# Turning the projection's rows on the vector engine, and gathering the sample's cache rows two at a time

### What does this kernel compute?

```python
xn = rmsnorm(h, norm1_w)
q, k, v, q_idx, k_idx, w_idx, z, xbc, dt_raw = project(xn, w_in)   # xn @ w_in, 1024 -> 2380 columns
...
# indexer: every query scores every admissible key and keeps the best 256
s = jnp.einsum('bthd,bsd->bths', q_idx, k_idx).astype(jnp.float32) * (IDX_DIM ** -0.5)
score = jnp.einsum('bths,bth->bts', jax.nn.relu(s), w_idx.astype(jnp.float32)) * (IDX_HEADS ** -0.5)
_, idx = lax.top_k(score, topk)
...
# sample: indexer keys, keys and values come out of a paged cache
kidx_past = pool_kidx[page_table].reshape(b, past, IDX_DIM)
k_sel = jnp.where(sel, pool_k[phys, off].astype(k_new.dtype), gather_rows(k_new, nidx))
v_sel = jnp.where(sel, pool_v[phys, off].astype(v_new.dtype), gather_rows(v_new, nidx))
```

### What does the change do?

In the projection the rows of x are loaded as blocks of 32 rows by 256 columns, one quarter of the columns to each quarter of the partitions, and the rows of the weights are loaded in the order that fits; a 32 by 32 block transpose on VectorE then writes the turned rows directly. The sums of squares come as 16 partial sums, added over the partitions by a small product on TensorE. GpSimd multiplies by the power and by the norm's weight (for the first group VectorE does both). The squares of the next group stand behind chunk index 4 and the normalising before GpSimd's last convolution of the group, the transposes between the token-major rows. Six of the eight bias rows of the first group are computed between its first chunks. In the sample's scoring ScalarE's counts are put between its copies. The gathers of the sample's scoring and attention wait for the one before last: two semaphores for each buffer take turns.

```diff
@@ project
         @block.sync
+            def load_rows(s, src):
+                groups = src.shape[0] // 32
+                for q in range(4):
+                    sp.dma_start(x[32 * q:32 * q + 32, s, 0:256 * groups].rearrange("p (h c) -> p h c", h=groups),
+                                 src[:, 256 * q:256 * q + 256].rearrange("(h i) c -> i h c", i=32)).then_inc(x_in[s], 16)
...
         @block.gpsimd
-            def normalise(g, parts, subs):
+            def normalise(g, subs, groups):
+                powers(g, 4 * (subs - 1) + groups)
+                each = [P, groups, D // 4]
                 for s in range(subs):
-                    pool.tensor_scalar(x[0:parts, s, :], x[0:parts, s, :], rstd[0:parts, s:s + 1], None, ALU.mult).then_inc(normed, 1)
+                    here = x[:, s, 0:256 * groups].rearrange("p (h c) -> p h c", h=groups)
+                    pool.tensor_tensor(here, here, bc(rstd[:, 4 * s:4 * s + groups].unsqueeze(2), each), ALU.mult)
+                    pool.drain()
+                    pool.tensor_tensor(here, here, bc(n1[:].unsqueeze(1), each), ALU.mult).then_inc(normed, 1)
...
             for g in range(NG):
                 for m in range(1, CT, 2):
+                    if m == CT - 1:
+                        normalise(g + 1, GROUP if g + 1 < NG else 1, 4 if g + 1 < NG else 1)
                     conv(g, m)
-                if g + 1 < NG:
-                    normalise(g + 1, P, GROUP)
-            normalise(NG, DEC, 1)
...
         @block.vector
+            def turn(g, s, groups):
+
+                if g:
+                    v.wait_ge(normed, 1 + (g - 1) * GROUP + s + 1)
+                    v.wait_ge(z_done, (g - 1) * GROUP + s + 1)
+                v.transpose(xT[:, :, s * P:s * P + 32 * groups].rearrange("p k (h i) -> p h k i", i=32),
+                            x[:, s, 0:256 * groups].rearrange("p (h k j) -> p h k j", h=groups, j=32)).then_inc(turned, 1)
...
                 for s in range(GROUP):
                     row_out(g * GROUP + s, s, P)
+                    if s and g + 1 < NG:
+                        turn(g + 1, s - 1, 4)
+                    if s == 2 and g + 1 == NG:
+                        turn(NG, 0, 1)
                     if g:
                         steps(h, *steps_rows(g, s))
+                if g + 1 < NG:
+                    turn(g + 1, GROUP - 1, 4)
...
         @block.scalar
+                    if m == 4:
+                        squares(g + 1, GROUP if g + 1 < NG else 1, 4 if g + 1 < NG else 1)
                     if g:
                         steps(h, *steps_beside(g, m))
                 silu(g, CT - 2)
                 silu(g, CT - 1)
-                if g + 1 < NG:
-                    squares(g + 1, P, GROUP)
...
         @block.tensor
-                if g:
-                    for s in range(GROUP):
-                        turn(g * GROUP + s, s, P)
-                pe.wait_ge(xt_ready, (g + 1) * (2 * GROUP) + FREE)
+                pe.wait_ge(turned, (g + 1) * GROUP)
@@ ssd_sample and score_sample
+def gather_keys(pool, kid, view, idx, kid_in, b0, b1):
+
+    for b in range(b0, b1):
+        for m in range(MG):
+            if m >= 2:
+                pool.wait_ge(kid_in[b][m % 2], 16 * (m // 2))
+            elif b > b0:
+                pool.wait_ge(kid_in[b - 1][m], 16 * MG // 2)
+            pool.indirect_dma_start(kid[:, b, m, :], None, view, bass.IndirectOffsetOnAxis(ap=idx[:, b, m:m + 1], axis=0)).then_inc(kid_in[b][m % 2], 16)
...
-            def copies(b):
+            def copies(b, between):
                 for m in range(MG):
+                    if m in (2, 3):
+                        next(between, None)
                     s.wait_ge(sm["t_ok"], MG * b + m + 1)
@@ attend_sample
-            def gather(dst, view, b, sem):
+            def gather(dst, view, b, sem, last, n):
+
                 for m in range(MG):
-                    pool.indirect_dma_start(dst[:, b % 2, m, :], None, view, bass.IndirectOffsetOnAxis(ap=idx[:, b, m:m + 1], axis=0)).then_inc(sem[b % 2], 16)
+                    if m >= 2:
+                        pool.wait_ge(sem[b % 2][m % 2], 16 * (MG // 2 * (b // 2) + m // 2))
+                    elif last is not None:
+                        pool.wait_ge(last[m], 16 * MG // 2 * n)
+                    pool.indirect_dma_start(dst[:, b % 2, m, :], None, view, bass.IndirectOffsetOnAxis(ap=idx[:, b, m:m + 1], axis=0)).then_inc(sem[b % 2][m % 2], 16)
...
-                gather(K, kview, b, k_in)
+                gather(K, kview, b, k_in, v_in[1 - b % 2] if b else None, (b - 1) // 2 + 1)
                 if b >= 2:
                     pool.wait_ge(sm["pv_ok"], b - 1)
-                gather(V, vview, b, v_in)
+                gather(V, vview, b, v_in, k_in[b % 2], b // 2 + 1)
```

More of the change, by code:

```diff
@@ L226, in project @@
         zst = a.sb("zst", [P, 2, 512])
-        n1 = a.sb("n1", [P, KD])
+        n1 = a.sb("n1", [P, D // 4])
         cw = a.sb("cw", [P, CT, 5])
[L229 to L232, removed]
+        ssq = a.sb("ssq", [P, 4 * GROUP])
+        ms = a.sb("ms", [P, 4 * GROUP])
+        rstd = a.sb("rstd", [P, 4 * GROUP])
+        half = a.sb("half", [P, 4 * GROUP])
         kid = a.sb("kid", [P, GROUP, HD])
@@ L253, in project @@
         x_in = [a.sem(f"x_in{s}") for s in range(GROUP)]
-        names = ("sq", "mean", "powd", "normed", "turned", "xt_ready", "cm_done", "cm_free", "conved_v", "conved_p", "silud", "rw_done", "rw_free",
+        names = ("sq", "summed", "mean", "powd", "normed", "turned", "cm_done", "cm_free", "conved_v", "conved_p", "silud", "rw_done", "rw_free",
                  "z_done", "z_free", "st_turned", "st_copied", "d_done", "d_copied", "d_turned", "d_act", "d_conv", "tail_t", "tail_ok", "last_out", "qi_st")
-        (sq, mean, powd, normed, turned, xt_ready, cm_done, cm_free, conved_v, conved_p, silud, rw_done, rw_free,
+        (sq, summed, mean, powd, normed, turned, cm_done, cm_free, conved_v, conved_p, silud, rw_done, rw_free,
          z_done, z_free, st_turned, st_copied, d_done, d_copied, d_turned, d_act, d_conv, tail_t, tail_ok, last_out, qi_st) = (a.sem(n) for n in names)
@@ L311, in _ @@
         def _(sp):
+            def load_rows(s, src):
[3 more added lines that the diff above has]
+                                 src[:, 256 * q:256 * q + 256].rearrange("(h i) c -> i h c", i=32)).then_inc(x_in[s], 16)
             for s in range(GROUP):
-                sp.dma_start(x[:, s, :], xp[0, s * P:(s + 1) * P, :]).then_inc(x_in[s], 16)
+                load_rows(s, xp[0, s * P:(s + 1) * P, :])
             sp.dma_start(rb[:], io["rel_bias"]).then_inc(par_in, 16)
             sp.dma_start(rb31[:], io["rel_bias"][BUCKETS - 1:BUCKETS, :].to_broadcast([BUCKETS, HEADS])).then_inc(par_in, 16)
-            sp.dma_start(n1[:], io["norm1_w"][0].rearrange("(k p) -> p k", p=P), allow_slow_non_contiguous=True).then_inc(par_in, 16)
+            for q in range(4):
+                sp.dma_start(n1[32 * q:32 * q + 32, :], io["norm1_w"][0:1, 256 * q:256 * q + 256].to_broadcast([32, D // 4])).then_inc(par_in, 16)
+            w_rows = io["w_in"][0].rearrange("(q k j) c -> k q j c", q=4, j=32)
             for k in range(KD):
-                sp.dma_start(w[:, k, 0:512], io["w_in"][0, k * P:(k + 1) * P, 0:512]).then_inc(w_q, 16)
+                sp.dma_start(w[:, k, 0:512], w_rows[k][:, :, 0:512]).then_inc(w_q, 16)
             for k in range(KD):
-                sp.dma_start(w[:, k, 512:Z0], io["w_in"][0, k * P:(k + 1) * P, 512:Z0]).then_inc(w_a, 16)
+                sp.dma_start(w[:, k, 512:Z0], w_rows[k][:, :, 512:Z0]).then_inc(w_a, 16)
             for j in range(4):
@@ L325, in _ @@
             for k in range(KD):
[L326 to L329, removed]
+                sp.dma_start(w[:, k, Z0:IN_DIM], w_rows[k][:, :, Z0:IN_DIM]).then_inc(w_b, 16)
             def store_masks(h):
@@ L341, in _ @@
                     if g + 1 < NG:
-                        sp.wait_ge(turned, 2 * (n - GROUP + 1))
-                        sp.dma_start(x[:, s, :], xp[0, n * P:(n + 1) * P, :]).then_inc(x_in[s], 16)
+                        sp.wait_ge(turned, n - GROUP + 1)
+                        load_rows(s, xp[0, n * P:(n + 1) * P, :])
                 if g + 1 == NG:
-                    sp.wait_ge(turned, 2 * NG * GROUP)
-                    sp.dma_start(x[0:DEC, 0, :], xs.rearrange("b t d -> (b t) d")).then_inc(x_in[0], 16)
+                    sp.wait_ge(turned, NG * GROUP)
+                    load_rows(0, xs.rearrange("b t d -> (b t) d"))
                     sp.dma_start(scst, io["state_conv"][0].rearrange("b j c -> (b j) c")).then_inc(sc_in, 16)
@@ L351, in _ @@
                     sp.dma_start(io["qT"][m][:, t0:t0 + GW], stage[:, m % 2, :]).then_inc(st_out[m % 2], 16)
+                if g == 0:
+                    sp.wait_ge(vec_cp, HEADS)
+                    for h in range(HEADS):
+                        sp.dma_start(io["skew"][h].rearrange("(q c) -> q c", c=384), vec[:, h, :]).then_inc(skew_w, 16)
```

(110 more changed lines are left out.)

5 lines of the change are left out of this document (2 added, 3 removed).

### Where does the old version spend its time?

The page is one execution under the profiler, slowest core; times in us unless marked ns, Lnnn a source line. Parts: engine busy times, 40 slices in busy tenths (PEclk is TensorE's granted clock), DMA queues, the critical chain, the costliest instruction groups (busy, mean ns, idle before and its releaser), DMA issues. The chain is left out here.

```text
span 3434.1 us, 43104 instructions
## 1 busy us (share of the span) xinstructions
PE 2804.8 (82%) x14178; PEld 1372.8 (40%) x14179; DVE 1616.4 (47%) x3740; ACT 1040.4 (30%) x1887; POOL 813.9 (24%) x940
## 2 busy tenths in 40 slices
PE   7999997987945667786775678997899999999970
PEld 3545454353532235554554444443233333333320
DVE  1146477786846678887663333455111111111117
ACT  1123263563324569874543220010000000000002
POOL 1404031123540323223223220000211111111125
PEclk9999998998857867998998778998999999999985
DMA  5010101012340211110003644642788677886758
GB/s 203 29 47 30 53 22 52 10 36 72 107 126 33 59 29 33 36 29 13 16 8 107 207 142 152 208 153 69 260 292 301 230 250 279 304 292 244 268 181 331
DMA packets 239488, 456.08 MB, mean 133 GB/s; under 512 B 39212, under 2 KB 92958, under 8 KB 239342
## 3 DMA queue, kind: packets, MB, share of 16 engines
q1 hardware_dynamic: 195838, 334.50, 28.3%
q0 software_dynamic: 27872, 89.48, 8.3%
q10 hardware_dynamic: 15632, 30.29, 2.4%
HBM read 368.53 MB, written 85.65 MB: 132 GB/s over the span
## 5 line engine op out<-in xcount | busy, mean ns | idle before, releaser
L779 PE MATMUL pj_cm<-pj_xT,pj_w 128*64 128x512 f32 (+1 forms) x1216 | 399.0, 604 | 5.7 <-ACT pj_xst L677 3.2
L3039 DVE TENSOR_TENSOR ex_hid<-ex_sg,ex_pgu 128x256 f32<-128x256 f32 x83 | 35.0, 421 | 586.5 <-ACT ex_sg L2999 586.5
L3068 PE MATMUL ex_pgu<-pre_down_wgu,ex_xT 128*64 128x512 f32 x1312 | 293.2, 600 | 13.2 <-DVE ex_xT L3035 13.2
L3068 PE MATMUL ex_pgu<-ex_wgu,ex_xT 128*64 128x512 f32 x1344 | 297.7, 595 | 0.7 <-issue 0.7
L2221 PE MATMUL ap_SB<-keep_kT,ap_qs 64*128 64x512 f32 (+3 forms) x640 | 167.7, 617 | 111.7 <-DVE ap_m L2153 79.5
L779 PEld LDWEIGHTS pj_cm<-pj_xT,pj_w 128*64 128x64 f32 (+1 forms) x1216 | 154.6, 164 | 242.7 <-issue 233.1
L2232 PE MATMUL ap_TB<-keep_const,ap_L 128*128 128x128 f32 x1088 | 175.9, 305 | 68.9 <-ACT ap_PT L2014 48.5
L2002 ACT ACTIVATE ap_L<-ap_L,ap_nm 128x128 f32<-128x128 f32 (+15 forms) x128 | 153.2, 1197 | 198.5 <-DVE ap_nm L2158 195.0
L2232 PEld LDWEIGHTS ap_TB<-keep_const,ap_L 128*128 128x128 f32 x1088 | 129.4, 153 | 149.2 <-ACT ap_L L2002 60.7
L2991 POOL DMA_INDIRECT ex_xg<-xn,ex_cur x168 | 161.4, 961 | 104.3 <-issue 104.3
L703 ACT ACTIVATE se_U<-se_sc,se_cand 128x512 bf16<-128x512 f32 (+4 forms) x141 | 162.1, 1151 | 59.2 <-DVEq L525 59.1
(11 more groups left out here) (552 smaller groups left out, 4643.7 us busy)
## 6 DMA issues: line engine op xcount, KB each, us to landing
pre_down_wgu<-in_w_gate SPq DMA_DIRECT2D x16, 2048.0 KB
pre_down_wgu<-in_w_up SPq DMA_DIRECT2D x16, 2048.0 KB
pre_down_wd<-in_w_down SPq DMA_DIRECT2D x16, 2048.0 KB, 9.4
ex_wgu<-in_w_gate SPq DMA_DIRECT2D x16, 2048.0 KB
ex_wgu<-in_w_up SPq DMA_DIRECT2D x16, 2048.0 KB
ex_wd<-in_w_down SPq DMA_DIRECT2D x16, 2048.0 KB
yslot<-ex_y ACTq DMA_DIRECT2D x166, 128.0 KB, 6.5
pj_x<-in_x_prompt SPq DMA_DIRECT2D x16, 512.0 KB, 4.8
```

Of the source, the lines that this page charges most:

```text
L779: mm = pe.matmul(cm[u % 2][cols * n:cols * n + cols, 0:width_], w[:, k, c0:c0 + cols], xT[:, k, 0:width_], start=(k == 0), stop=(k == KD - 1))
L3039: v.tensor_tensor(hid[:], sg[:], pgu[:, DE // 2:DE], ALU.mult).then_inc(sm["hid_ok"], 1)
L3068: mm = pe.matmul(pgu[BR * t:BR * t + BR, :], xT[:, k, :, :], wgu[par][:, k, :, 256 * t:256 * t + 256], start=(k == 0), stop=(k == KD - 1))
```

### How fast was the old version?

| | before |
|---|---|
| median of 3 runs | 3430.51 us (3418.92 to 3430.85) |
| the profiled execution | 3435.91 us |
| its span in the profile | 3434.1 us |
| TensorE busy | 2804.8 us (82%) |
| VectorE busy | 1616.4 us (47%) |
| ScalarE busy | 1040.4 us (30%) |
| GpSimd busy | 813.9 us (24%) |
| DMA | 456.08 MB, mean 133 GB/s |

### What happened to the run time?

New time over old: 1.0274, so slower.

| | before | after |
|---|---|---|
| median | 3431.59 us (3418.92 to 3438.97, 8 runs) | 3525.25 us (3521.53 to 3534.88, 8 runs) |
| ratio, 95% interval | | 1.0274 [1.0257, 1.0291] |
| the profiled execution | 3435.91 us | 3519.3 us |
| its span | 3434.1 us | 3517.2 us |

The kernel became 2.7% slower; the forecast was 3413 us, and its upper bound 3434 us.

The account below looks back on a forecast made before the run. In the projection the tensor engine, busy nearly throughout, was taken as the bound, so its gaps count. Terms 9 + 6 - 7 + 4 + 6 = 18 us gained gave 3413 us, range 3391 to 3434.

Parts of the forecast that it names:

- At the start earlier chunks and bias products moved behind them balance out.: Start of the projection: gain from earlier first chunks and cost of bias products moved behind them cancel, counted as nothing.
- First two borders: Between 512-token groups in the projection: turning rows on the vector engine shrinks TensorE's 6.3 us to about 2 each, 9 gained.
- Third border: Before the projection's last group: quarter squares on ScalarE and GpSimd's two passes delay VectorE's search steps, 7 us lost.
- Sample rows: TensorE's 12.63 us wait before the sample's rows: rows ready before the prompt's end, four last search steps stay, 6 us gained.
- Scoring: Sample's scoring: interleaved counts start some 4 us earlier on the chain of searches ending the stage, 4 us gained.
- Attention: Sample's attention: two gathers in flight shorten VectorE's stall between the scores' end at 1885.7 and 1892.60, 6 us gained.
- The strongest way to the other side: Third group's searches fall 20 us behind, throttled gathers expose 2 to 3 us per sequence; near 3455 us; slower 0.12.

### Why was the prediction wrong?

The main cause of the 2.7% is the new order in which the projection's weights are loaded. The source pattern of each transfer has an outermost dimension of 4, and the loads run on about a quarter of the DMA engines: a share of 0.26 to 0.30 at 100 GB/s, where they had run at 365 to 418. SyncE's queue is blocked behind them, the stores of the first query chunks are issued at 125.29 us in place of 49.45, and TensorE waits 58.40 us for ScalarE's staging buffers. With the same bytes loaded by transfers whose outermost dimension is 32, the share was 1.0, the wait 9.08 us, and the kernel took 3461.74 us, 1.0112 of the time before on the same chip in place of 1.0274. That is some 55 of the 94 us lost. Some 17 more came back when the sample's gathers were not held as well (3444.72 us on that chip), and the rest when GpSimd's second pass over the rows was left out too (1.0000 of the time before).

Term by term, as the prediction had them:

- **"At the start earlier chunks and bias products moved behind them balance out."** This is the step that failed. It weighed products of TensorE against each other and put the new transfers at nothing, though the change loads the weights in a new order. The first chunk did not begin earlier but 1.3 us later, and the first group then lost 62.5 us: 58.4 of wait and six pairs of bias products of some 0.8 us each between the chunks, less 4.9 at its border. The other 4 us were not isolated; 1.7 of them are the group's last z products, 8.81 us in place of 7.11. What the sentence did weigh came out nearly even: with the weights in the better transfers and the sample's gathers not held (below: the repaired kernel), the first chunk began at 34.89 in place of 38.85 us, and the bias products cost 5 us. The second group still began 8.4 us late there, with a wait of 8.60 us for the stores left.
- **First two borders, 9 us gained.** The mechanism and the size were right: each border shrank from 6.3 to 1.41 us, 9.8 together. But the second group lost 8.6 us as a whole. GpSimd's two passes over the rows ran beside VectorE's search, whose operations slowed (from the kernel before to the repaired one, 0.55 to 2.19 us for one of them and 6.4 to 13.3 for the end of the search), and TensorE waited 13.50 us for VectorE's row copies, where it had waited 1.04. The prediction had the two passes only as a delay of GpSimd's last convolution.
- **Third border, 7 us lost.** The size came out (the group lost 7.5), in part by luck: the border itself became 3 us shorter, the loss came ahead of it, and the weights of its two causes were not as given. In the repaired kernel, moving the squares away gave 3.7 us in this group; leaving out GpSimd's second pass brought it from 195.1 to 184.7 us, which is 2.9 under the 187.6 of before, and the second from 177.5 to 170.4. With that pass left out the kernel took the time of the kernel before, ratio 1.0000 [0.9984, 1.0016].
- **Sample rows, 6 us gained:** 4.0, the last search steps still hold TensorE for 16.45 us. **Scoring, 4 us gained:** 4.1; no run changed the place of the counts by itself, so the cause is not shown.
- **Attention, 6 us gained.** The sign was wrong. The stall did go: VectorE's first reduction, which had begun 6.9 us after the scores, began with their end. But GpSimd now issues a gather only when the one before last has landed, mostly 1 to 3 us after it issued the last and up to 8.1, where it had been 0.30, and TensorE's waits before it turns the keys grew from 7.5 to 39.2 us. The stage lost 15.8 us. With the gathers not held and all else as in the changed kernel the waits were 10.0 us, the stage 235.7 us long against 253.3, and the stall was back with 5.7 us. With the weights in the better transfers, not holding the gathers took the kernel from 3461.74 to 3444.72 us on one chip. The prediction saw one stall in the first sequence and took it for the price of gathers in flight; the traffic that made it also brought the later keys in time.
- **The strongest way to the other side** was throttled gathers, 2 to 3 us for each of eight sequences, beside searches that fall 20 us behind. The gathers cost about that (15.8 us for eight is 2.0 each). The searches were to hold the third group; it lost 7.5 us and the second 8.6. So this way was named for the right reason and given too little chance, but it ended near 3455 us; the loads, which carried the kernel to 3525.25, were not in it.

What stays open: the rows put most of VectorE's delay in the second group beside GpSimd's two passes (6.9 us) and less beside its later convolution (2.6), but no run changed one without the other. And with the weights in the better transfers the rows of the next group, four transfers of 32 partitions for each subtile, still stand ahead of the stores of the query chunks, with about 9 us of wait left; that order was not tried the other way round, so this is argued from the queue.

### What carries over to other kernels?

When a diff rearranges the source of a load, cost the load anew even if its bytes are the same: look at the size of the outermost dimension and at the partitions of each transfer, and follow what stands behind it on the same queue. Holding gathers back exchanges one visible stall for latency in each later one, so sum the waits over all sequences before trusting the one in the trace. Work moved to an engine that was idle can slow a busy one beside it, as GpSimd's passes slowed VectorE's search here: look for what the busy engine does in the same microseconds.

### What did the runs show of the hardware?

Three transfer shapes with the same weights: 128 partitions in one dimension 365 to 418 GB/s, 32 partitions 171 to 210 GB/s, both at a full share of busy DMA engines (1.00 to 1.06), and 128 partitions as 4 by 32 about 100 GB/s at a share of 0.26 to 0.30. A share of 1.0 thus says that the engines are occupied, not that they move what they could. And a VectorE operation with two inputs of 128 numbers each, 0.35 and 0.55 us beside GpSimd operations with one tensor operand, took 2.19 us beside one with two and ended with it.
